# A hybrid decoder layer on eight cores: 512-token convolution tiles, a new source for the decay rows, and a new order of the mixer's chunk

## What was changed

- The convolution's 48 units are one block of 128 channels by 512 tokens each (8 + 4 matmuls of 512 columns); 15 run ahead of the loop and three in each of chunks 0 to 10. The copy, tanh and product of a unit are each one instruction.
- The decay rows: `acs` is copied once to device memory (`acsd`) and into a second tile `acs2`, in two sets of 51 partitions (0 to 50 and 64 to 114); `md` has two buffers, each filled by two copies from `acsd`. The mask product comes first; the decay products of heads q even and q odd use the lower and the upper set of partitions.
- `wT` is gone; the weights are multiplied in place in `L`.
- Order of the chunk: diagonal and carried-state products, then a projection and a late convolution, then turns, then state products, then the turn of the last output. On VectorE: x scaling and its decay scaling (as before a VectorE instruction) come right after the outputs, the gate comes ahead of the state sum.
- GpSimd's halo copy is split in head and tail. Semaphores of later stages are reused.

```diff
-            PR = [(S, j) for S in range(8) for j in range(6)]
+            PR = [(S, j) for S in range(4) for j in range(12)]
+            AHEAD = 15
...
-                        for h in range(16):
-                            src = acs[h:96:32, c.c0:c.c0 + c.R]
-                            dst = md[16 + h:96:32, h * 128:h * 128 + c.R]
-                            e.dma_start(out=dst, in_=src).then_inc(*md_in.up(ci, h))
+                        sp.wait_ge(acd_out, 2)
+                        if ci >= 2:
+                            sp.wait_ge(seg_mm, ci - 2, seg_n(ci - 2) - 1)
+                        for d in range(2):
+                            e.dma_start(out=c.md[48 + 64 * d:51 + 64 * d],
+                                        in_=acsd.rearrange("j (q d h) t -> j q d h t", q=2, d=2)[:, :, d, :, c.c0:c.c0 + c.R]).then_inc(*md_in[ci % 2].up(ci, d))
...
-                        for b in range(2):
-                            blk = 2 * j + b
-                            for kc in range(8):
-                                i = e.matmul(bank("P", S, j)[:, b * 256:(b + 1) * 256], lhsT=wx[:, kc, blk * 128:(blk + 1) * 128],
-                                             rhs=hT[:, kc, S * 256:(S + 1) * 256], start=(kc == 0), stop=(kc == 7))
+                        for kc in range(8):
+                            i = e.matmul(bank("P", S, j)[:, :], lhsT=wx[:, kc, j * 128:(j + 1) * 128],
+                                         rhs=hT[:, kc, S * 512:(S + 1) * 512], start=(kc == 0), stop=(kc == 7))
...
-                            e.matmul(out, lhsT=c.acs, rhs=c.md[:, hs, :], start=True, stop=False)
-                            e.matmul(out, lhsT=idb[c.rs, c.rs], rhs=c.NEG.unsqueeze(1).to_broadcast([c.R, c.hq, c.R]),
+                            e.matmul(out, lhsT=idb[:, c.rs], rhs=c.NEG.unsqueeze(1).to_broadcast([128, 4, c.R]), start=True, stop=False)
+                        for q in qs:
+                            ks = slice(64 * (q % 2), 64 * (q % 2) + 51)
+                            e.matmul(bank("sg", ci, q)[c.rs, 0:4 * c.R].rearrange("p (h l) -> p h l", h=4), lhsT=c.acs[ks], rhs=c.md[ks, q // 2],
                                      start=False, stop=True).then_inc(*seg_mm.up(ci, q))
... TensorE, order of the loop
                     for ci in CH:
-                        if pair_of(ci, 0):
-                            conv_proj(*pair_of(ci, 0))
-                        if ci:
-                            turn_m(ci - 1)
                         ydiag(ci)
                         if ci == 16:
                             sample_out(15)
                         yoff(ci)
+                        if pair_of(ci, 0):
+                            conv_proj(*pair_of(ci, 0))
+                        if late_of(ci):
+                            conv_mm(*late_of(ci))
                         if 1 <= ci < 16:
                             sample_out(ci - 1)
                         if ci < 16:
-                            states(ci)
+                            turn_x(ci + 1)
                         if pair_of(ci, 1):
                             conv_proj(*pair_of(ci, 1))
...
                         if ci < 16:
-                            turn_x(ci + 1)
+                            turn_b(ci + 1)
+                            states(ci)
+                        if ci:
+                            turn_m(ci - 1)
+                        if ci < 16:
                             segs(ci + 1, range(2))
... VectorE, order of the loop
                     for ci in CH:
                         outputs(ci)
+                        if late_of(ci):
+                            conv_out(*late_of(ci))
+                        if ci < 16:
+                            dt_x(ci + 1)
+                        if ci < 15:
+                            decay_x(ci + 1)
+                        gate(ci)
                         if ci < 16:
                             add_state(ci)
-                        gate(ci)
-                        if ci < 16:
-                            dt_x(ci + 1)
                             weights(ci + 1, range(1))
                         if pair_of(ci, 0):
                             conv_out(*pair_of(ci, 0))
                         if ci < 16:
                             weights(ci + 1, range(1, 2))
-                            if ci < 15:
-                                decay_x(ci + 1)
-                        scaled(ci)
                         if pair_of(ci, 1):
                             conv_out(*pair_of(ci, 1))
-                        if pair_of(ci, 2):
-                            conv_out(*pair_of(ci, 2))
+                        scaled(ci)
```

More of the change, by code:

```diff
@@ L29, with __init__ @@
 class Sig:
-    def __init__(self, sem, name, order, step):
+    def __init__(self, sem, name, order, step, base=0):
         self.sem = sem
@@ L37, in __init__ @@
         self.order = [o if isinstance(o, tuple) else (o,) for o in order]
-        self.at = {o: (i + 1) * step for i, o in enumerate(self.order)}
+        self.at = {o: base + (i + 1) * step for i, o in enumerate(self.order)}
+        self.total = base + len(self.order) * step
         assert len(self.at) == len(self.order), name
@@ L146, in build_program, with signal, landed @@
         bankb = [b.bitcast(BF16) for b in banks]
[L148 to L152, removed]
+        done = {}
+        def signal(name, order, after=None):
+            if after is None:
+                done[name] = Sig(st.enter_context(nc.semaphore(name)), name, order, 1)
+            else:
+                done[name] = Sig(done[after].sem, name, order, 1, done[after].total)
+            return done[name]
+        def landed(name, order, after=None):
+            if after is None:
+                done[name] = Sig(st.enter_context(nc.semaphore(name)), name, order, 16)
+            else:
+                done[name] = Sig(done[after].sem, name, order, 16, done[after].total)
+            return done[name]
         seen = {e: {} for e in ("pe", "act", "dve", "pool", "sp")}
@@ L856, in phase_B @@
         def phase_B():
[L857 to L881, removed]
-            r1 = [m_tm.bitcast(F32), h0T.bitcast(F32)]
[L883 to L893, removed]
+            S1 = Bump(arena, abf, [(O_SPARE + 768, O_SPARE + 4736)])
+            S2 = Bump(arena, abf, [(O_G + 6144, O_G + 8448)])
+            S3 = Bump(arena, abf, [(O_FREE, ARENA_WORDS)])
@@ new lines, in phase_B @@
+            o_ygz = S1.take(2048)
+            yb = S1.fview(o_ygz, 1024)
+            gz = [S1.bview(o_ygz + 1024 + i * 512, 1024) for i in range(2)]
+            dA3 = S1.fview(o_ygz, 17 * 96).rearrange("p (t j h) -> p t j h", t=17, j=3)
+            xbss = S1.bf(12 * 64).rearrange("p (b c) -> p b c", b=12)
+            snw = S1.f32(1024)
+            hst = S2.f32(1024)
+            o_L = S2.take(1024)
+            Lb = S2.bview(o_L, 2048)
+            raws = S2.bview(o_L, 12 * 112).rearrange("p (b c) -> p b c", b=12)
@@ new lines, in phase_B @@
+            B_tm = S2.bf(256).rearrange("p (g n) -> p g n", g=2)
+            cbm = S2.bf(256)
+            o_xb = S3.take(6144)
+            xbcs = [S3.bview(o_xb + i * 3072, 12 * 512).rearrange("p (b t) -> p b t", b=12) for i in range(2)]
+            acs = S3.bview(o_xb + 3072, NT)
+            scv = S3.fview(o_xb + 3072 + 1056, 1536)
+            yfm = S3.fview(o_xb, 512)
+            hout = S3.fview(o_xb + 512, 1024).rearrange("p (a c) -> p a c", a=8)
+            rawtm = S3.fview(o_xb + 1536, 1536)
@@ new lines, in phase_B @@
+            h0b = [S.bf(1024).rearrange("p (a c) -> p a c", a=8) for S in (S3, S1)]
+            md = [S3.bf(1024) for _ in range(2)]
+            acs2 = S3.bf(NT)
+            Eall = S3.f32(3 * 272).rearrange("p (j c) -> p j c", j=3)
+            hst_bf = S3.bf(1024)
+            o_xdt = S3.take(1024)
+            xdt = S3.bview(o_xdt, 1024)
+            xdd = S3.bview(o_xdt + 512, 1024)
+            dAx = S3.fview(o_xdt, 1024)
+            m_tm = S3.bf(1024)
+            h0T = S3.bf(1024)
+            r1 = [m_tm.bitcast(F32), h0T.bitcast(F32)]
@@ L895, in phase_B @@
+            rawb = [S3.bf(516)[:, 0:515] for _ in range(2)]
+            carry = S3.bf(40)[:, 0:36].rearrange("p (b i) -> p b i", b=12)
+            st8 = S3.f32(16)
+            SEL = cb[:, B_NEGI:B_NEGI + 8]
+            NEGS = cb[:, B_NEGS:B_NEGS + 64]
             CH = range(17)
@@ L915, in take @@
                 unit[x] = len(unit)
-            for n in range(9):
+            for n in range(AHEAD):
                 take("P", *PR[n])
@@ L951, in phase_B @@
                     take("yo", ci, g)
+                if pair_of(ci, 0):
+                    take("P", *pair_of(ci, 0))
+                if late_of(ci):
+                    take("Q", *late_of(ci))
                 if ci < 16:
+                    take("xs", ci + 1)
+                if pair_of(ci, 1):
+                    take("P", *pair_of(ci, 1))
+                if 12 <= ci < 15:
+                    take("rs", ci - 12)
```

(101 more changed lines are left out.)

120 lines of the change are left out of this document (52 added, 68 removed).

## The program it belongs to

```python
xbc, conv_new = _causal_conv(xbc, conv_prev, conv_w, conv_b)      # 4 taps, 1536 channels, silu
dt = softplus(dt_raw + dt_bias);  a = -exp(a_log)
x = (xf * dt[..., None])                                          # chunks of 128 tokens, 16 heads
a_cs = cumsum(dt * a)
cb = einsum("bclgn,bcsgn->bcgls", Cc, Bc)
wmat = cb * exp(where(tril, a_cs[l] - a_cs[s], -inf))             # decay matrix of every head
y_diag = einsum("bcghls,bcsghp->bclghp", wmat, x)
decay = exp(a_cs[..., -1:] - a_cs)
st = einsum("bclgn,bcghl,bclghp->bcghpn", Bc, decay, x)
h = h * exp(a_cs[..., -1]) + st                                   # scan over chunks
y_off = einsum("bclgn,bcghpn,bcghl->bclghp", Cc, h_in, exp(a_cs))
y = rmsnorm_of_2_groups((y_diag + y_off + xh * d_skip) * silu(z)) * ssm_norm
```

## The kernel as it stood

| what | value |
|---|---|
| median of 3 runs | 1305.23 us (1300.15 to 1426.66) |
| profiled execution | 1308.44 us, span 1306.9 us on core 1 |
| spans of the 8 cores | 1286.7 to 1306.9 us |
| granted TensorE clock | 0.964 to 0.976 |
| busy: PE / DVE / ACT / POOL | 1165.7 (89%) / 663.9 (51%) / 480.6 (37%) / 426.1 (33%) us |

### One profiled run, no edit

The page is one execution under the profiler, slowest core; times in us unless marked ns, Lnnn a source line. Parts: engine busy times, 40 slices in busy tenths (PEclk is TensorE's granted clock), DMA queues, the critical chain, the costliest instruction groups (busy, mean ns, idle before and its releaser), DMA issues.

```text
span 1306.9 us, 24452 instructions; the slowest of 8 cores (1286.7 to 1306.9 us)
## 1 busy us (share of the span) xinstructions
PE 1165.7 (89%) x7864; PEld 633.3 (48%) x7864; DVE 663.9 (51%) x1198; ACT 480.6 (37%) x916; POOL 426.1 (33%) x603
## 2 busy tenths in 40 slices
PE   1799989788888756999999899999999999999985
PEld 0455547677666533444444344444444444444432
DVE  1476653788888844334343245523344435343366
ACT  2676545577666643211111143321111121212143
POOL 3205620244444322342332222223323232433342
PEclk9999987999999976999999999999999999999997
DMA  9890110122222361955843542253123030303023
GB/s 206 193 188 33 38 57 10 26 35 35 35 35 38 43 78 48 140 104 127 138 113 98 133 125 80 67 103 65 21 45 63 3 65 1 65 2 65 1 113 153
DMA packets 104289, 97.60 MB, mean 75 GB/s; under 512 B 27555, under 2 KB 86435, under 8 KB 104134
## 3 DMA queue, kind: packets, MB, share of 16 engines
q0 software_dynamic: 54480, 38.31, 22.0%
q1 hardware_dynamic: 49686, 57.73, 14.8%
HBM read 111.72 MB, written 24.43 MB: 104 GB/s over the span
## 4 chain that ended last, share of the span: by engine, by line
PE 53%; DMA 3%; issue 2%; DVE 1%; ACT 1%; POOL 0%; DVEq 0%; POOLq 0%; ACTq 0%; SPq 0%
PE bank L2046 17%; PE bank L2068 17%; PE bank L2028 4%; PE bank L1979 4%; PE bank L1987 4%; PE bank L1991 4%; PE bank L1983 2%; DMA arena<-sssm 2%; DMA arena<-xin 1%; DVE arena L2211 1%; PE bank L2000 1%; PE bank L2014 0%; DVE arena L2157 0%; ACT arena L2133 0%; ACT arena L2108 0%
## 5 line engine op out<-in xcount | busy, mean ns | idle before, releaser
L2211 DVE TENSOR_TENSOR arena<-arena,bank 128x512 f32<-128x512 f32 (+1 forms) x272 | 185.5, 687 | 272.0 <-PE bank L2068 270.4
L2046 PE MATMUL bank<-arena 128*128 128x512 bf16 (+1 forms) x1280 | 237.1, 342 | 12.2 <-ACT arena L2108 9.7
L2068 PE MATMUL bank<-arena 128*128 128x512 bf16 (+1 forms) x1088 | 245.6, 384 | 2.4 <-DVE arena L2211 2.4
L2244 POOL TENSOR_TENSOR arena<-arena 128x512 bf16<-128x512 bf16 (+1 forms) x160 | 141.5, 889 | 269.5 <-ACT arena L2108 269.4
L2108 ACT ACTIVATE arena<-bank 128x512 bf16<-128x512 f32 (+1 forms) x160 | 83.2, 522 | 329.5 <-PE bank L2046 322.5
L2046 PEld LDWEIGHTS bank<-arena 128*128 128x128 bf16 x1280 | 108.7, 98 | 136.5 <-issue 17.8
L2068 PEld LDWEIGHTS bank<-arena 128*128 128x128 bf16 (+1 forms) x1088 | 107.3, 99 | 132.4 <-issue 11.9
L1184 PE MATMUL bank<-arena 128*128 128x256 bf16 x768 | 94.8, 279 | 7.7 <-DVE arena L1587 6.1
L2259 POOL TENSOR_TENSOR arena<-arena 128x512 bf16<-128x512 f32 (+1 forms) x40 | 42.9, 1077 | 147.0 <-DVE arena L2148 123.8
L1184 PEld LDWEIGHTS bank<-arena 128*128 128x128 bf16 x768 | 75.4, 100 | 26.4 <-issue 13.5
L2028 PE MATMUL bank<-arena 128*128 128x512 bf16 (+1 forms) x272 | 64.1, 392 | 5.8 <-DVE arena L2182 5.1
(11 more groups left out here) (224 smaller groups left out, 1690.8 us busy)
## 6 DMA issues: line engine op xcount, KB each, us to landing
arena<-xin SPq DMA_DIRECT2D x32, 512.0 KB, 6.9
arena<-sssm SPq DMA_DIRECT2D x16, 512.0 KB, 5.4
nss<-arena SPq DMA_DIRECT2D x16, 512.0 KB, 3.5
arena<-w_up POOLq DMA_DIRECT2D x8, 1024.0 KB, 9.5
arena<-w_down POOLq DMA_DIRECT2D x8, 1024.0 KB, 13.6
yout<-arena SPq DMA_DIRECT2D x16, 512.0 KB, 2.6
gzd<-arena SPq DMA_DIRECT2D x16, 256.0 KB, 2.2
arena<-sssm POOLq DMA_DIRECT2D x16, 256.0 KB, 5.8
```

Of the source, the lines that this page charges most:

```text
L2046: i = e.matmul(banks[6 + f % 2][:, 0:n], lhsT=wup[p % 2][:, kc, f * 128:(f + 1) * 128], rhs=hT[:, kc, c0:c0 + n], start=(kc == 0), stop=(k ...
L2068: i = e.matmul(banks[down_bank[m]][0:rows, :], lhsT=upT[k % 2][:, f, j0:j0 + rows], rhs=wdn[p % 2][:, f, half * 512:(half + 1) * 512], sta ...
L2211: e.tensor_tensor(out=x1[0:rows, t, hs], in0=x1[0:rows, t, hs], in1=banks[down_bank[m]][0:rows, :], op=ALU.add).then_inc(*x1_add.up(p, t, ...
L2244: e.tensor_tensor(out=upT[k % 2][:, f, 0:n], in0=rl[f % 2][:, 0:n], in1=rl[f % 2][:, 0:n], op=ALU.mult).then_inc(*up_set.up(k, f))
```

## Timing with the edit

Change in run time: +1.8%.

| | before | after |
|---|---|---|
| ratio of the undisturbed runs, with 95% interval | 1 | 1.0176 [1.009, 1.0263] |
| undisturbed runs, us | 1300.15, 1305.23 | 1322.93, 1323.88, 1330.24 |
| profiled execution, time / span, us | 1308.44 / 1306.9 | 1330.24 / 1328.7 |
| median span of the cores of die 0 / die 1, us | 1300.7 / 1296.3 | 1316.6 / 1322.1 |
| busy DVE / POOL, us | 663.9 / 426.1 | 681.2 / 411.4 |

The changed kernel is slower by 1.8%, where 1.6% faster had been forecast. The interval, 0.9 to 2.6%, is clear of zero; whether the loss is over 2% it leaves open. The medians of all executions (1365.95 and 1327.06 us) hold some in which the cores of a die ran at a lower clock and took longer, so only the undisturbed ones are compared.

The account below looks back on a forecast made before the run. TensorE was taken to bound the steady chunk once copies left the path. Mixer: 201.5 + 58 = 259.5 us before, 15.6 + 153 + 69 = 237.6 after; 22 us less, 1284 us, range 1267 to 1301.

Parts of the forecast that it names:

- TensorE then bounds the steady chunk: Mixer loop after the change: TensorE sets the steady chunk at 13.9 us, waits mostly hidden; 11 chunks take 153 us.
- this loop alone fills the period: Mixer before the change: issue (10.94 us), landing of decay-row copies and decay products make up the steady chunk's 15.5 us.
- Fifteen convolution units ahead of the loop instead of nine: Before the mixer loop: six more units run ahead, at 2.6 us each without overlap of their ends, +15.6 us.
- The chunks without convolution: End of the mixer loop: 4 x 14.5 = 58 us before, paced by copies; after, 6 of 11.5 us, 69.
- VectorE's convolution output: VectorE in the mixer: two pieces of together 0.88 us become one of about 0.59 us, 0.9 us a chunk.
- The forecast's case for a slower kernel: Mixer: six chunks without filler take 15 us each, steady ones stay at 15.5; 276 us, total 1322; slower 0.03.

## Review

### Why the prediction was wrong

**The main cause.** Forecast were 1284 us and 13.9 us for a steady chunk; measured were 1322.93 to 1330.24 us and 17.67 us. The kernel became 1.8% slower because of the order in which VectorE, and with it GpSimd, take up their work in a chunk. The tiles and the copies of the change need not cost this: with both of them kept and VectorE's order mended the loss is gone. The change queued the chunk's last convolution output ahead of the norm's scaling and of the next outputs. Its tanh came 2.50 us late, and its addition of 1 then began 0.09 us behind GpSimd's decay of the state and was held for 1.96 us instead of 0.29. The steady chunk grew from 15.5 to 17.67 us. With the scaling put back ahead of that output, and nothing else, the chunk is 15.33 us and the ratio falls from 1.0176 to 0.9971 [0.9955, 0.9987]. With the collision alone taken away (the decay starts later) the chunk is 16.01 us and the ratio 1.0006. With both of these edits and the state sum put back ahead of the gate the chunk is 14.58 us and the ratio 0.9879 [0.9839, 0.992], most of the 1.6% that had been forecast.

**"TensorE then bounds the steady chunk", 13.9 us.** This step failed. It set the chunk at TensorE's busy time and took the waits as hidden by the new order. The busy time came out as forecast (31.42 of 40 us, 13.9 us a chunk), but the waits were not hidden, and they made the chunk 17.67 us. Forecast were 153 us for the 11 chunks; they took 188.9 us. As its rows read, the chunk is held by a ring of hand-overs: state sum, bank, decay products, exp, squares, norm, scaling, outputs. Even with the late scaling, the collision and the late state sum all removed the chunk was 14.58 us, with a wait of 1.08 us for the norm's factor left in each. That this ring also sets those 14.58 us is argued from that wait and not shown by an edit.

**The copies as what paced the kernel before, "this loop alone fills the period".** This step failed too. Issue, landing and decay products of a batch did add up to 15.5 us, the period, but the landing was not read from a row; it was what the period left over, so the sum had to come out. No row of the steady chunk shows TensorE waiting for a copy. With a second buffer for the decay rows the steady chunk of the kernel before stayed at 15.51 us. The copies held only the chunks without convolution, and more than estimated there: 14.5 us each had been forecast, and the first two took 19.4 and 21.7 us, 14.5 and 14.35 with the second buffer. So the change had less to win in the steady chunks than was booked for it.

**Fifteen convolution units ahead of the loop instead of nine, +15.6 us.** Close: from the first convolution product to the first product with the carried state the time grew by 17.7 us.

**The chunks without convolution, 58 us before and 69 after.** Both came out longer, 68.6 and 81.0 us (up to the first projection of the next stage). That their difference, +12.4 us, is near the +11 of the forecast is luck: before, the copies held these chunks longer than forecast (waits of 4.03 and 6.49 us); after, it was the order again. The first of the six chunks still had a late convolution in it and took 17.5 us, and in three of them the scaling met the state's decay as well: a pair took 3.06, 3.06 and 3.10 us instead of 1.41. The next three took 13.4, 11.2 and 12.9 us, where 11.5 was forecast; with the three edits of order together they took 11.6, 11.7 and 11.7.

**VectorE's convolution output.** It was priced at 594 ns, the mean of a group of other products with "(+1 forms)": 32 of them have 512 columns, 8 have 64, and the median is 687 ns. The new product took 751 ns, against 0.88 us for the two halves before. Saved are 0.13 us a unit instead of 0.29, some 0.5 us less a chunk.

**The gate ahead of the state sum** stands in the diff and had no term in the sum. It delays the bank that the next mask product needs: with the sum alone put first again the chunk was 16.47 us, 1.20 less, and the ratio 1.0076 [1.0054, 1.0098].

**The forecast's case for a slower kernel,** 1322 us, came close to the measured time by luck. It had steady chunks of 15.5 us and chunks without convolution of 15 us; measured were 188.9 / 11 = 17.2 us on average and, with the way to the next stage in it, 81.0 / 6 = 13.5 us.

Such a collision is described in the Trainium skill, page "SBUF — State Buffer", section "Who interferes with whom": a VectorE instruction in a mode that uses two ports and a GpSimd instruction shut each other out for the whole instruction, and whichever issues first goes first. The trace agrees: the same addition took 1.96 us when it began 0.09 us after the decay and 0.29 us when it began 0.10 us before it.

**Left open.** In these two traces 5.8 us of the difference stand behind the mixer, 788.4 against 794.2 us, and a little more of TensorE's waiting there is for state updates (4.7 against 3.0 us). The changed kernel with the scaling first also has a long remainder (1300.4 - 503.3 = 797.1 us), but with all three edits of order it is 1284.8 - 494.0 = 790.8 us, so the tiles and copies as such do not lengthen it. Why it varies was not tried. What the tiles, the copies and TensorE's new order are each worth was not measured apart from one another. What holds the steady chunk of the kernel before at 15.5 us was not isolated either; that the copies do not is shown.

### What to carry to other kernels

When engines hand work round a ring, the order within each queue can be worth more than the busy time of the busiest engine: before moving an operation, write down when its input is ready and what stands behind it in the same queue. Here a convolution output delayed the scaling that everybody waited for, at 2.3 us a chunk. And before booking a gain for a loop whose parts add up to the period, look for the idle time of the engine that would be released: in the steady chunk of the kernel before no row showed a wait for the copies, in the last chunks two did, 4.03 and 6.49 us.

### What the runs showed of the hardware

Two tenths of a microsecond decided what a short addition cost. The in-place addition to 128x512 bf16 on VectorE took 0.29 us alone, 1.96 us behind GpSimd's 1.90 us product of 128x1024 f32, and 0.29 us just ahead of it, where GpSimd's took 1.95. The other way round GpSimd pays as well: where its product began 0.41 us behind a pair of scaling products it took 2.11 us, and the pair 3.06 us instead of 1.41. VectorE's products that read a bank ran beside the same GpSimd product at their usual speed: with the decay moved into their time their means were 685 and 688 ns, as before (683 and 688).

Two decay products on different halves of the partitions took the time of one. Rows of the kernel before (one product of 96 rows), and of the kernel after (two mask products of all 128 rows, one behind the other in the queue, and then two decay products of 51 rows, on partitions 0 to 50 and 64 to 114):

```profile
408.42 0.38 PE L1206 MATMUL bank<-arena 96*128 96x512 bf16 x1
```

```profile
271.39 0.60 PE L1229 MATMUL bank<-arena 128*128 128x512 bf16 x2
...
414.69 0.39 PE L1232 MATMUL bank<-arena 51*128 51x512 bf16 x2
```

The Trainium skill describes this in "TensorE: Matmul & The Clock Gate", section "Part 3: Packing small matmuls — row/col tiling": matmuls on separate row groups of the array run at the same time. The trace agrees: 0.39 us for the two, against 0.60 us for two products that fill all rows.
